# GpSimd takes two weight subtractions, and ScalarE's copies move ahead of a weight conversion, in a two-block transformer kernel

### What does this kernel compute?

```python
def conformer_conv(h, w_in, b_in, dw, dw_b, ln_g, ln_b, w_out, b_out):
    a, g = jnp.split(h @ w_in + b_in, 2, axis=-1)
    u = a * jax.nn.sigmoid(g)
    u = lax.conv_general_dilated(u, dw[:, None, :], ..., feature_group_count=d) + dw_b   # 31 taps, causal
    u = jax.nn.silu(layer_norm(u, ln_g, ln_b))
    return u @ w_out + b_out
...
x = x + g1 * conformer_conv(rms_norm(x) * (1 + sc1) + sh1, ...)
```

### What was edited?

The low halves of units 8 and 9 are made by GpSimd (`split_low`) instead of VectorE. They have a semaphore of their own, `pool_split`, for which TensorE waits ahead of these units and SyncE ahead of each refill from the first of their places on. On ScalarE, the 12 copies of strip 3 now stand in one row and `conv_copy(1)` follows them; the high half of unit 8 comes after both. As groups 1, 2 and 3 are now asked for in one call, the wait for `conv(1)` stands ahead of the first copy.

```diff
+POOL_UNITS = (CONV_OUT, CONV_OUT + 1)
+BY_POOL = [WHERE[w] for w in POOL_UNITS]
...
 def consumed(n):
-    return n + 1 - FIRST_UNITS
+    return sum(1 for m in range(FIRST_UNITS, n + 1) if m not in BY_POOL)
+
+def split_by_pool(n):
+    return sum(1 for m in range(n + 1) if m in BY_POOL)
...
                     sp.wait_ge(unit_consumed, consumed(n - RING))
+                    if split_by_pool(n - RING):
+                        sp.wait_ge(pool_split, split_by_pool(n - RING))
...
                 if s == CONV_OUT + 1:
-                    shift_copies(3, (1, 2))
+                    shift_copies(3)
+                    conv_copy(1)
                     split_hi(CONV_OUT)
-                    shift_copies(3, (3,))
-                    conv_copy(1)
...
+            def split_low(w):
+                n = WHERE[w]
+                hi, lo = halves(w)
+                pool.wait_ge(weight_hi, (w + 2 if w + 1 in AHEAD else w + 1) - FIRST_UNITS)
+                nc.gpsimd.tensor_tensor(lo, places[PLACE[n]].rearrange("p (k c) -> p k c", k=KT),
+                                        hi.bitcast(F32), ALU.subtract).then_inc(pool_split, 1)
...
+            for w in POOL_UNITS:
+                if w < WO:
+                    split_low(w)
...
                     build_blocks(3)
-                    split_lo(CONV_OUT)
...
-                    if s > FIRST_UNITS and s not in AHEAD and s not in BEHIND and s != CONV_OUT:
+                    if s > FIRST_UNITS and s not in AHEAD and s not in BEHIND and s not in POOL_UNITS:
                         split_lo(s)
...
+                if w in POOL_UNITS:
+                    pe.wait_ge(pool_split, split_by_pool(WHERE[w]))
                 pe.wait_ge(unit_consumed, consumed(WHERE[w]))
```

More of the change, by code:

```diff
@@ L433, in build @@
         weight_hi = sem("weight_hi")
+        pool_split = sem("pool_split")
         unit_done = sem("unit_done")
@@ L1075, in _ @@
                     scale(m, m, sm[:, p % 3, 10 + t:11 + t], None, ALU.mult).then_inc(alibi_scaled_pool, 1)
+            for w in POOL_UNITS:
+                if w >= WO:
+                    split_low(w)
             pool.wait_ge(acts_lo, SET[10])
@@ L1101, in split_lo @@
                          hi.bitcast(F32), ALU.subtract)
-                if w in AHEAD:
+                if w in AHEAD and w - 1 not in POOL_UNITS:
                     assert WHERE[w] == WHERE[w - 1] + 1
                     ins.then_inc(ahead_split, 1)
-                    dve.wait_ge(ahead_split, sorted(AHEAD).index(w) + 1)
+                    dve.wait_ge(ahead_split, sum(1 for a in AHEAD if a <= w and a - 1 not in POOL_UNITS))
                 else:
```

### What does the profiler show before the change?

One profiled execution on the slowest core, in us unless ns is written; L12 is line 12 of the kernel. 1 busy time (PEld: TensorE's weight loads), 2 busy tenths in 40 slices (PEclk: granted clock), 3 DMA queues, 4 the chain that ended last, 5 costly groups with the idle time before them and its releaser, 6 DMA issues.

```text
span 1189.1 us, 18289 instructions
## 1 busy us (share of the span) xinstructions
PE 1162.0 (98%) x7488; PEld 993.7 (84%) x7488; DVE 910.5 (77%) x1372; ACT 599.7 (50%) x806; POOL 58.9 (5%) x85
## 2 busy tenths in 40 slices
PE   7999999999999999999999999999999999999997
PEld 6976888888988868899999888888888887888776
DVE  6798788888879777999977665884857675777757
ACT  4597666556544566755465333322212323464873
POOL 0100000000000030000000000000000000000740
PEclk9999999999999999999999999999999999999999
DMA  9985568787769614777765453342443342343000
GB/s 370 340 318 199 212 258 289 283 323 275 283 225 337 252 37 161 286 262 256 270 217 178 157 197 110 138 161 88 155 163 142 110 148 96 134 142 107 2 1 36
DMA packets 34582, 229.51 MB, mean 193 GB/s; under 512 B 4161, under 2 KB 4929, under 8 KB 8258
## 3 DMA queue, kind: packets, MB, share of 16 engines
q1 hardware_dynamic: 33986, 227.18, 52.9%
q0 software_dynamic: 512, 1.16, 0.4%
HBM read 226.11 MB, written 1.05 MB: 191 GB/s over the span
## 4 chain that ended last, share of the span: by engine, by line
PE 83%; DVE 7%; ACT 4%; issue 2%; DMA 1%; POOL 1%; SPq 0%; ACTq 0%; DVEq 0%
PE prod L1937 17%; PE prod L1931 16%; PE prod L1933 15%; PE prod L1932 15%; PE prod L1938 9%; PE prod L1948 2%; ACT w_hi L648 1%; DVE w_lo L1100 1%; PE misc L2111 1%; PE prod L1883 1%; PE misc L2213 1%; DMA raw<-stream 1%; PE prod L2201 1%; POOL cond L1083 1%; PE prod L2188 1%
## 5 line engine op out<-in xcount | busy, mean ns | idle before, releaser
L1100 DVE TENSOR_TENSOR w_lo<-raw,w_hi 128x2048 fp32r<-128x2048 f32 x129 | 295.4, 2290 | 186.0 <-ACT w_hi L648 185.7
L648 ACT ACTIVATE w_hi<-raw 128x2048 fp32r<-128x2048 f32 x129 | 247.1, 1916 | 363.8 <-PE prod L1933 215.8
L1931 PE MATMUL prod<-X_both,w_hi 128*128 128x256 f32 (+1 forms) x656 | 217.7, 332 | 2.6 <-DVE X_both L1337 1.2
L1932 PE MATMUL prod<-X_both,w_hi 128*128 128x256 f32 (+1 forms) x656 | 214.5, 327 | 0.0
L1933 PE MATMUL prod<-X_both,w_lo 128*128 128x256 f32 (+1 forms) x656 | 214.4, 327 | 0.0
L1937 PE MATMUL prod<-X_both,w_hi 128*128 128x512 f32 x592 | 211.7, 402 | 1.8 <-DVE X_both L1337 1.8
L1938 PE MATMUL prod<-X_both,w_lo 128*128 128x256 f32 x592 | 166.2, 281 | 0.0
L1931 PEld LDWEIGHTS prod<-X_both,w_hi 128*128 128x128 f32 x656 | 124.4, 190 | 19.1 <-DVE w_lo L1100 2.5
L1937 PEld LDWEIGHTS prod<-X_both,w_hi 128*128 128x128 f32 x592 | 111.1, 188 | 32.3 <-DVE X_both L1337 3.0
L1932 PEld LDWEIGHTS prod<-X_both,w_hi 128*128 128x128 f32 x656 | 124.5, 190 | 10.7 <-issue 0.2
L1933 PEld LDWEIGHTS prod<-X_both,w_lo 128*128 128x128 f32 x656 | 124.5, 190 | 10.5
(11 more groups left out here) (346 smaller groups left out, 1936.0 us busy)
## 6 DMA issues: line engine op xcount, KB each, us to landing
raw<-stream SPq DMA_DIRECT2D x200, 1024.0 KB, 4.9
V<-first_chunks SPq DMA_DIRECT2D x8, 512.0 KB, 13.0
V<-stream SPq DMA_DIRECT2D x2, 1024.0 KB, 15.9
X<-x_features SPq DMA_DIRECT2D x1, 1024.0 KB, 6.3
raw<-first_chunks SPq DMA_DIRECT2D x2, 512.0 KB, 7.5
C<-first_chunks SPq DMA_DIRECT2D x2, 512.0 KB, 18.1
V<-cond_rows SPq DMA_DIRECT2D x1, 1024.0 KB
C<-ctx_features SPq DMA_DIRECT2D x1, 1024.0 KB, 7.0
```

The costliest lines, as they stand in the source:

```text
L648: A(halves(w)[0], places[PLACE[n]].rearrange("p (k c) -> p k c", k=KT), ACT.Copy).then_inc(weight_hi, 1)
L1100: ins = tt(lo, places[PLACE[n]].rearrange("p (k c) -> p k c", k=KT), hi.bitcast(F32), ALU.subtract)
L1931: mm(out, lhs_hi, rhs_hi, start=start, stop=False)
L1932: mm(out, lhs_hi, rhs_lo, start=False, stop=False)
```

### How long did it take before?

| | us |
|---|---|
| median of 3 runs | 1189.25 (1189.1 to 1190.38) |
| the profiled execution, whole | 1190.95 |
| the profiled execution, span in the trace | 1189.1 |
| TensorE (PE) busy | 1162.0, 98% |
| VectorE (DVE) busy | 910.5, 77% |
| ScalarE (ACT) busy | 599.7, 50% |
| GpSimd (POOL) busy | 58.9, 5% |

### Faster or slower?

The kernel needs nearly the same time, 0.49% more.

| | before | after |
|---|---|---|
| median of the runs, us | 1189.17 (1188.4 to 1190.38) | 1194.76 (1193.82 to 1195.62) |
| the profiled execution, whole, us | 1190.95 | 1194.11 |
| its span, us | 1189.1 | 1192.3 |

The changed kernel takes 1.0049 of the time of before, with a 95% interval of 1.0036 to 1.0061: slower by 5.8 us (4.3 to 7.3).

A forecast was written before the change was run, and what follows sets the result against it. Ahead of token_columns, PE's row, hanging on ScalarE, and VectorE's additions were taken to end within 0.3 us. VectorE's delay +3.8 (ScalarE's 0.64 included) and clock +0.6 gave +4.4 on 1189.25: 1193.6 us, range 1188.3 to 1196.0.

The forecast's parts named there:

- ScalarE's reordering: Strip 3's copies without unit 8's high half in their middle: conv_sums(1) and the fillers' end 0.64 us earlier.
- VectorE's relief: Two subtractions of 2.29 us leave VectorE: third addition near 107.3, 1.1 us ahead of PE, shortening nothing by itself.
- GpSimd's subtraction: Each unit's subtraction on GpSimd: 4.3 us of reading that holds VectorE's two-SBUF-input instructions, 5.3 us in all.
- tail of 1.0: Last 1.0 us of each GpSimd subtraction, after its reading, when VectorE can already go.
- +4.0 to +4.4: Alternative estimate from two skill pages, at 4.497 us per GpSimd subtraction, against 3.6 to 4.0 us for the third addition.
- Who is held: On VectorE: L1678 waits from 102.24 to 105.5 first; then the second addition or L1683 waits, until 110.8 or 111.5.
- TensorE's wait: After the fillers, ahead of token_columns: idle about four us for VectorE's third addition, +3.8 us with the 0.64 included.
- The clock: Behind PE's idle wait: granted clock may drop for 3.4 us, costing 0 to 1.7 us, taken as 0.6.
- What is covered: Low halves and refills of units 8 and 9 come later but in time, costing nothing.
- Sum: Whole kernel: +3.8 and +0.6 make +4.4 us, put on the median 1189.25, giving 1193.6.
- VectorE is hardly held: Rival: GpSimd releases reads in pieces, holds of 0.41 us are covered under conv(3): 1188.6; hardly or partly held, chance 0.32.

The follow-up runs named there:

- e2: The changed kernel with ScalarE's old order of copies and high halves, GpSimd still subtracting units 8 and 9: 1190.11 us, ratio 1.0015.
- e7: The changed kernel in ScalarE's old order, with GpSimd subtracting unit 8 alone and unit 9 back on VectorE: 1188.63 us, ratio 0.999.
- e3: The changed kernel with each GpSimd subtraction replaced by three writes of zeros that read nothing: 1187.6 us, ratio 0.9992.
- e5: The changed kernel with each GpSimd subtraction replaced by raw weights times 1.0, one tensor input: 1194.75 us, ratio 1.0043.
- e4: The changed kernel with 13 instead of 4 filler matmuls between conv(3) and token_columns: 1193.59 us, ratio 1.0032.
- e8: The changed kernel with each GpSimd subtraction issued as eight instructions of 256 columns: 1189.07 us, ratio 0.9994.
- e1: The kernel before with only ScalarE's new order, VectorE keeping both subtractions: 1194.36 us, ratio 1.0054.
- e10: The kernel before, but VectorE makes both halves of unit 8 early and subtracts unit 9 behind the norm; ScalarE's copies precede unit 9's high half: 1190.14 us, ratio 1.0006.

### Why was the prediction right, step by step?

The forecast was 1193.6 us, the measurement 1194.76. The mechanism was the forecast one: VectorE stands still beside GpSimd's subtractions, TensorE waits for it, and the clock falls behind the wait. Which rows are held was forecast wrongly, and that the end still came out is partly luck. By its steps:

**ScalarE's reordering, -0.64.** Right: the first column goes from 10.20 to 9.65, -0.55. The first copy starts 88.25, 0.13 us after `conv(1)`'s last row ends (87.74 + 0.38), where 0.04 was allowed. Against e2 and e7, with the old order and 9.92 and 9.93, the saving is only 0.27, so its size is known no better than 0.3 to 0.6.

**VectorE's relief, worth nothing by itself.** Right. e3 is the change without its holds: the third addition ends 8.8 us behind the start of `conv_sums(1)`, forecast 9.0 (107.3 less 98.31), and `token_columns` starts 9.93 us behind it, set by TensorE.

**GpSimd's subtraction, 5.3 us.** Nearly right in length: 5.11 for the first, and 4.93 for the second (10.04 less 5.11); 4.54 where it meets nobody (e2, e7). The Trainium skill (GPSIMD Engine Reference, section 3.1) gives 4.497 us, which agrees with the 4.54. The inner division was off. The forecast took the hold as 4.3 us and a tail of 1.0 in which VectorE could already go. L1270's pair ends at 99.19 + 5.68 = 104.87; less a usual 0.7 for one of them VectorE got going near 104.2, 0.1 us before GpSimd's 104.33. There is next to no tail. The tail of 1.0 was read from a scaling, which has one tensor input, and e5's operation with one tensor input has a tail too, about 1.9 us; the two-input subtraction has not. (The 0.6 us that the prediction names for the row at 1146.90 is from that row's end to GpSimd's; VectorE got going 1.0 before it.) The Trainium skill (SBUF — State Buffer, section "Summary: rules for kernel authors") says that with two SBUF inputs on VectorE while GpSimd reads SBUF, the second one to issue blocks until the first finishes. This row agrees to 0.1 us; e5, where VectorE goes about 1.9 us before GpSimd's end, does not. The +4.0 to +4.4 that the prediction works out behind this step is the delay of the third addition alone, without the 0.6 of the clock; counted from `conv(1)`'s last matmul that delay is 4.42 us (24.49 less 20.07).

**Who is held.** The place of the first hold was wrong. The forecast read from the earlier trace rows that the back-to-back pair L1245 would keep GpSimd off until 101.2, with L1678 the first to wait. In the changed kernel GpSimd began at 99.22, just after the pair's first, and was ahead of its second; the same in e2 (99.31 in 99.28). The second of the pair, by itself:

```profile
99.80 5.08 DVE L1270 TENSOR_TENSOR V<-V,rows 128x512 f32<-128x512 f32 x1
```

GpSimd stood too: its 5.11 us are 0.57 more than the 4.54 where it meets nobody, about the 0.58 from its start to this row's start, so by this estimate it waited until the first of the pair was through. The second hold fell on L1703, the old L1678, 1.5 us into GpSimd's second instruction, hence 3.28 and not the full length. The third addition ends 14.8 us behind the start of `conv_sums(1)` (112.23 less 97.39), forecast 14.1 to 14.6, because two misses nearly cancel. The second hold is over earlier, 11.7 us behind that start (105.83 + 3.71 - 0.43 = 109.11, less 97.39), where the forecast had 12.5 to 13.2. But more of VectorE's work is left behind it, 3.1 us instead of 2.06 or 0.94.

**TensorE's wait, +3.8 with the 0.64 in it.** A little small: the first two columns together grow from 20.13 to 24.55, by 4.4. The wait itself was said to be about 4 and is 4.80.

**The clock, +0.6 (bounds 0 to 1.7).** Mis-sized: 1.43 by e4. The forecast thought that much of what follows is waiting for small VectorE steps; but the matmuls between these steps are on the same chain, and L1858's rows of eight went from 1.16 to 2.08 us.

**What is covered, nothing.** Right: no matmul of units 8 and 9 waits for a low half, and what TensorE waits for behind them is as before.

**Sum.** +4.4 was forecast, +5.85 is the stage: 0.6 of the shortfall is the wait and 0.83 the clock. Of the rivals, "VectorE is hardly held" is what e8 turned the kernel into, with 1189.07 against the 1188.6 given for it.

**What the prediction did not see.** It laid the loss on GpSimd. The runs show that the reordering alone costs as much (e1), and that the two costs do not add up: the second column is 9.93 (old order, VectorE), 11.61 (old order, GpSimd), 14.42 (new order, VectorE) and 14.90 (new order, GpSimd). The new order costs 4.5 us with VectorE and 3.3 with GpSimd; GpSimd costs 1.7 us in the old order and 0.5 in the new one. Unit 8's high half, ready 6.5 us behind `conv(1)`'s last matmul before and 11.4 in e1 (99.07 less 87.65), takes its subtraction into the norm whichever engine does it: on VectorE as work, on GpSimd as a hold.

### What carries over to other kernels?

Before giving work to GpSimd, list VectorE's instructions with two SBUF inputs that will run beside it: each can stand still until near the GpSimd instruction's end, so put that work where VectorE is idle (e7, no cost), or cut it into small instructions (e8, 1.9 us held instead of 7.7). When a producer is moved later, price its consumer's new place too, since e1 shows the cost of that alone. When TensorE is made to wait some 5 us, look at the granted clock behind the wait; here fillers gave back 1.43 us.

### What was not expected of the hardware?

GpSimd got in between two back-to-back VectorE instructions in all six kernels where it was ready there (99.22 within a pair begun at 99.19). It started 0.02 to 0.04 us into the first of the pair each time, so this is one situation seen six times. In the earlier trace rows it started 0.06 us into the row at 1116.25, and the subtraction behind that row kept its 0.42 us; why the two differ was not tested. And in e5 an operation with one tensor input took longer than one with two, 5.6 against 5.0 us, and let VectorE go earlier: L1270's pair ended at 104.18, so its second, if it took its usual 0.7, got going near 103.5, about 1.9 us before the end of GpSimd's first instruction (99.49 + 5.87 = 105.36). Why the hold ends so differently in the two cases stays open.

The same matmuls at the same granted clock do not always run at the same pace. Here are the groups by line in the same stretch of work, 142 to 208 us before and 146 to 212 us after, with a granted clock of 1.00 in both (count, busy us, mean ns):

```profile
L1937 PE MATMUL prod<-X_both,w_hi 128*128 128x512 f32 x112 | 40.3, 404 | 0.5 <-DVE X_both L1337 0.5
```

```profile
L1961 PE MATMUL prod<-X_both,w_hi 128*128 128x512 f32 x112 | 39.6, 399 | 0.5 <-DVE X_both L1362 0.5
```

In the profiled executions of all kernels but e10 the work behind unit 8's first matmul took 1071.7 us (e8) to 1074.3 (before). One execution's span can therefore not tell 2 us; the stage and the repeated runs can.
